# Gated delta rule on unnormalised keys and queries, with the norms as per-token scales and the decay rows loaded by DMA

## The edit

The token rows of q and k are no longer normed. The grams read the convolved columns (`cs`) as they are. The key's inverse norm enters through per-token scales (`sc`): one of beta times the norm for v, one of beta times its square for the lower matrix and, times exp(gc), for `kp`. The query's norm is left out, and its squared sum enters the epsilon under the root of the output's rms. The cumulative gate rows are formed once for all heads by nine matmuls, written to DRAM, and one row a head is loaded into all partitions; the decay matrix is exp(-|difference|), masked by GpSimd. `q_t`, the decayed query columns, is exp of that row times `cs`, made by GpSimd.

```diff
@@ SyncE
+            def load_gc(x):
+                wait(sp, mask_done, 14 * x)
+                sp.dma_start(lo_flat[:, 0:T], gc_dram[bass.ds(x, 1), :].to_broadcast([P, T])).then_inc(gc_in, 16)
...
+                    sp.wait_ge(g_rows_moved, 2)
+                    sp.dma_start(gc_dram, gc_rows).then_inc(gc_out, 16)
+                    sp.wait_ge(gc_out, 16)
+                    load_gc(0)
...
                     load(*unit(h, "v"), OFF_QKVB + 2 * D + (h + 1) * P)
+                    load_gc(h + 1)
@@ ScalarE
             def out_root(h):
-                act.wait_ge(o_sq, NT * h + NT)
-                nc.scalar.activation(ssq[:, 3, :, 1], ssq[:, 3, :, 0], ACT.Sqrt, scale=1.0 / P, bias=m.cst[:, C_EPS:C_EPS + 1]).then_inc(o_root, 1)
+                act.wait_ge(o_eps, h + 1)
+                nc.scalar.activation(ssq[:, 3, :, 1], ssq[:, 3, :, 0], ACT.Sqrt, scale=1.0 / P).then_inc(o_root, 1)
...
-                root(1)
-                root(2)
+                act.wait_ge(sum_sq, 3 * h + 3)
+                nc.scalar.activation(ssq[:, 1, :, 1], ssq[:, 0, :, 1], ACT.Sqrt, bias=m.cst[:, C_EPS:C_EPS + 1]).then_inc(rooted, 1)
                 take(h, "q", 0)
                 take(h, "q", 1)
-                for t in range(NT):
-                    turned(t)
+                act.wait_ge(gc_in, 16 * h + 16)
+                nc.scalar.activation(q_t[:, :], lo_flat[:, 0:T], ACT.Exp).then_inc(eg_done, 1)
+                act.wait_ge(eg_done, h + 1)
                 for x in range(3):
                     k, n = PARTS[x]
-                    act.wait_ge(clamp_done, 6 * h + 2 * x + 2)
-                    nc.scalar.activation(lo_t[0:n, 4 * x:4 * x + k, 0:n], lo_t[0:n, 4 * x:4 * x + k, 0:n], ACT.Exp, scale=-1.0).then_inc(decay_done, 1)
-                    nc.scalar.activation(qk_t[0:n, 4 * x:4 * x + k, 0:n], qk_t[0:n, 4 * x:4 * x + k, 0:n], ACT.Exp).then_inc(decay_done, 1)
+                    act.wait_ge(dist_done, 3 * h + x + 1)
+                    nc.scalar.activation(lo_t[0:n, 4 * x:4 * x + k, 0:n], qk_t[0:n, 4 * x:4 * x + k, 0:n], ACT.Exp).then_inc(decay_done, 1)
                     if x == 0:
                         take(h, "q", 2)
@@ VectorE
-                def norm(x):
+                def sums(x):
                     a, b = 4 * x, 4 * x + PARTS[x][0]
                     dve.wait_ge(squared, 3 * h + x + 1)
-                    nc.vector.tensor_reduce(ssq[:, 0, a:b, :], bt[:, a:b, 0:2, :], AX.X, ALU.add).then_inc(sum_sq, 1)
...
-                    nc.vector.tensor_tensor(qk, qk, ssq[:, 2, a:b, :].rearrange("p t (k o) -> p t k o", o=1).to_broadcast([P, b - a, 2, P]), ALU.mult).then_inc(normed, 1)
...
-                    nc.vector.tensor_tensor(orow[:, a:b, :], tok[:, a:b, 0, :], by_token(K_EGC)[:, a:b, :], ALU.mult).then_inc(qd_done, 1)
+                    nc.vector.tensor_reduce(ssq[:, 0, a:b, :], sqs[:, a:b, :, :], AX.X, ALU.add).then_inc(sum_sq, 1)
+
+                def scale_columns():
...
+                    nc.vector.tensor_scalar(sc[:, QE, :], ssq[:, 0, :, 0], EPS * P * P, EPS * EPS * P * P, ALU.mult, ALU.add)
...
+                    nc.vector.reciprocal(sc[:, RS, :], ssq[:, 1, :, 1]).then_inc(scales, 1)
...
+                    nc.vector.tensor_tensor(sc[:, BRS, :], sc[:, RS, :], col[:, K_BETA, :], ALU.mult).then_inc(scales, 1)
...
+                    nc.vector.tensor_tensor(sc[:, BP, :], sc[:, BRS, :], sc[:, RS, :], ALU.mult).then_inc(scales, 1)
...
+                    nc.vector.tensor_tensor(sc[:, BPE, :], sc[:, BP, :], col[:, K_EGC, :], ALU.mult).then_inc(scales, 1)
...
-                    nc.vector.tensor_scalar(lo_t[0:n, a:b, 0:n], dif[0:n, 0:k, 0:n], 0.0, None, ALU.max).then_inc(clamp_done, 1)
-                    nc.vector.tensor_scalar(qk_t[0:n, a:b, 0:n], dif[0:n, 0:k, 0:n], 0.0, None, ALU.min).then_inc(clamp_done, 1)
+                    nc.vector.scalar_tensor_tensor(out=d, in0=d, scalar=-1.0, in1=d, op0=ALU.mult, op1=ALU.min).then_inc(dist_done, 1)
...
+                dve.wait_ge(o_sq, NT * h + NT)
+                nc.vector.tensor_tensor(ssq[:, 3, :, 0], ssq[:, 3, :, 0], sc[:, QE, :], ALU.add).then_inc(o_eps, 1)
@@ GpSimd
-                nc.gpsimd.tensor_tensor(kp[:, :, :], tok[:, :, 1, :], by_token(K_BEGC), ALU.mult).then_inc(kp_done, 1)
+                nc.gpsimd.tensor_tensor(kp[:, :, :], tok[:, :, 1, :], by_scale(BPE), ALU.mult).then_inc(kp_done, 1)
...
+                pool.wait_ge(eg_done, h + 1)
+                nc.gpsimd.tensor_tensor(q_t[:, 0:LP], q_t[:, 0:LP], cs[:, 0, 0:LP], ALU.mult).then_inc(q_scaled, 1)
+                wait(pool, v_mm_s, 2 * h)
+                nc.gpsimd.tensor_tensor(wq[:, :, 1, :], q_t[:, LP:T].rearrange("p (b l) -> p b l", l=LS),
+                                        css[:, 0, :].rearrange("p (b l) -> p b l", l=LS), ALU.mult).then_inc(q_scaled, 1)
@@ TensorE
+                for t in range(TT):
+                    nc.tensor.matmul(m.ps[0:H, 2 + t // 4, t % 4 * P:t % 4 * P + P], g_t[:, t, :], tri, start=True, stop=True)
+                nc.tensor.matmul(m.ps[0:H, 4, 0:NS], g_t[0:NS, TT, :], m.cst[0:NS, C_TRI4:C_TRI4 + NS], start=True, stop=True).then_inc(g_rows_mm, 1)
...
                 def grams(i):
-                    pe.wait_ge(bt_moved, NT * h + (7 + i if i < 2 else min(2 * i + 2, NT)))
...
-                        mm = nc.tensor.matmul(out[:, :, 0:n], bt[:, t, 0, 0:n], bt[:, t, 0:2, 0:n], start=True, stop=True)
+                        src = cs[:, 0:2, t * P:(t + 1) * P] if t < TT else css[:, 0:2, :]
+                        mm = nc.tensor.matmul(out[:, :, 0:n], src[:, 1, :], src, start=True, stop=True)
...
                 piece(h, "q", 0)
                 piece(h, "q", 1)
-                for t in range(4):
-                    turn(t)
-                sums(0)
-                for t in range(4, NT):
-                    turn(t)
-                    if t in (5, 7, 8):
-                        piece(h, "q", 2, (t - 4) // 2 if t < 8 else 2, 3)
-                    if t == 6:
-                        sums(1)
-                sums(2)
                 grams(0)
                 grams(1)
+                piece(h, "q", 2)
+                grams(2)
+                grams(3)
                 piece(h, "z", 0)
-                grams(2)
                 piece(h, "z", 1, 0, 3)
-                grams(3)
                 grams(4)
```

More of the change, by code:

```diff
@@ L1126, with delta_heads @@
 GW = 32 + H
-def delta_heads(nc, m, w_in, w_next, oa_hi_dram, oa_lo_dram, oa_dram, o_dram, state, conv_prompt, conv_sample, delta_prompt, delta_sample):
+def delta_heads(nc, m, w_in, w_next, gc_dram, oa_hi_dram, oa_lo_dram, oa_dram, o_dram, state, conv_prompt, conv_sample, delta_prompt, delta_sample):
     with ExitStack() as ctx:
@@ L1144, in delta_heads @@
             sem(n) for n in ("padded", "conv", "silu", "tail", "tail_mm", "tail_moved", "tail_out"))
-        tok_mm, tok_moved, squared, sum_sq, rooted, rs_done, rs_q, normed = (
-            sem(n) for n in ("tok_mm", "tok_moved", "squared", "sum_sq", "rooted", "rs", "rs_q", "normed"))
+        tok_mm, tok_moved, squared, sum_sq, rooted, scales = (
+            sem(n) for n in ("tok_mm", "tok_moved", "squared", "sum_sq", "rooted", "scales"))
         vt_mm, vb_done, silu_v = sem("vt_mm"), sem("vb"), sem("silu_v")
[L1148 to L1151, removed]
+        staged, kp_done, kd_done, km_done, eg_done, q_scaled = (
+            sem(n) for n in ("staged", "kp", "kd", "km", "eg", "q_scaled"))
+        gc_in, diff_done, dist_done, decay_done, tri_done, gq_mm, low_done, qk_done = (
+            sem(n) for n in ("gc_in", "diff", "dist", "decay", "tri", "gq_mm", "low", "qk"))
+        g_rows_mm, g_rows_moved, gc_out, o_eps = (sem(n) for n in ("g_rows_mm", "g_rows_moved", "gc_out", "o_eps"))
         mask_done, p_mm, p_moved, u_turned, t_mm, t_moved, r_mm, u_done, w_mm, w_moved = (
@@ L1188, in delta_heads @@
         kd = sb("kd", [P, NT, P])
-        bt = sb("bt", [P, NT, 3, P])
+        sqs = sb("sqs", [P, NT, 2, P])
+        q_t = sb("q_t", [P, T])
+        sc = sb("sc", [P, 5, NT])
         lo_t = sb("lo_t", [P, NT, P])
@@ L1207, in delta_heads @@
         pp = sb("pp", [P, 2, 4, P])
-        dif = pp[:, 0, :, :]
         km = tt[0:NS, :, :, :].rearrange("p a b d -> p (a b) d")
@@ L1215, in delta_heads @@
         sts = sb("sts", [P, NB, P])
-        flat = bt[:, :, :, :].rearrange("p t k d -> p (t k d)")
-        g_x, g_na, g_lg = flat[0:GW, 0:T], flat[0:H, T:2 * T], flat[0:H, 2 * T:3 * T]
+        flat = sqs[:, :, :, :].rearrange("p t k d -> p (t k d)")
+        g_x, g_na, g_lg = flat[0:GW, 0:T], flat[0:H, T:2 * T], q_t[0:H, :]
+        gc_rows = g_lg
+        lo_flat = lo_t[:, :, :].rearrange("p t d -> p (t d)")
+        RS, BRS, BP, BPE, QE = range(5)
         flat = kp[:, 0:2, :].rearrange("p t d -> p (t d)")
@@ L1276, in tile, with gram_bank, by_scale @@
             return (P, slice(t * P, (t + 1) * P)) if t < TT else (NS, slice(0, NS))
-        def turn_bank(t):
-            return (4, 5, 2, 3)[t % 4]
+        def gram_bank(i):
```

(148 more changed lines are left out.)

## What the kernel has to compute

```python
c = silu(conv4(qkv));  q, k, v = split(c)
q = q * rsqrt(sum(q*q) + 1e-6);  k = k * rsqrt(sum(k*k) + 1e-6)      # per head and token
beta = sigmoid(b);  g = -exp(a_log) * softplus(a + dt_bias)
q = q * dk ** -0.5;  gc = cumsum(g)                                  # within a chunk
decay = exp(where(incl, gc[:, None] - gc[None, :], -inf))
lower = where(strict, (k * beta) @ k.T * decay, 0)
u, w = solve(I + lower, [v * beta, k * beta * exp(gc)])
qk = q @ k.T * decay
for each chunk:
    v_new = u - w @ S
    o = (q * exp(gc)) @ S + qk @ v_new
    S = S * exp(gc[-1]) + (k * exp(gc[-1] - gc)).T @ v_new
o = rmsnorm(o, norm_w) * silu(z)
```

## Where the time went without the edit

| | before |
|---|---|
| median of 3 runs (lowest to highest) | 3525.42 us (3525.02 to 3536.01) |
| profiled execution, its own time | 3538.03 us |
| profiled execution, span of the core | 3536.4 us |
| mean granted TensorE clock | 0.987 |
| TensorE matmul busy (PE) | 3431.3 us, 97% |
| weight load busy (PEld) | 3267.6 us, 92% |
| VectorE busy (DVE) | 1996.4 us, 56% |
| ScalarE busy (ACT) | 1498.3 us, 42% |
| GpSimd busy (POOL) | 764.1 us, 22% |
| delta stage | about 1660 to 2530 us, about 103 us a head |

### Profiler output for the unedited kernel

The page is one execution under the profiler, slowest core; times in us unless marked ns, Lnnn a source line. Parts: engine busy times, 40 slices in busy tenths (PEclk is TensorE's granted clock), DMA queues, the critical chain, the costliest instruction groups (busy, mean ns, idle before and its releaser), DMA issues. The chain is left out here.

```text
span 3536.4 us, 65039 instructions
## 1 busy us (share of the span) xinstructions
PE 3431.3 (97%) x25088; PEld 3267.6 (92%) x25088; DVE 1996.4 (56%) x3406; ACT 1498.3 (42%) x3103; POOL 764.1 (22%) x628
## 2 busy tenths in 40 slices
PE   7999999999999999998999999999999999999998
PEld 7999999988888888776999999999999899999998
DVE  6655556754555555543666656666442765556555
ACT  5222235545555455432544443444422732223444
POOL 3332311102122222000332233333001232331000
PEclk9999999999999999999999999999999999999999
DMA  4232246722222223597111110113332332233654
GB/s 161 77 88 73 76 154 207 235 84 74 67 67 67 68 73 93 180 368 265 28 44 44 43 31 24 37 44 129 128 99 79 104 91 73 77 87 126 207 192 140
DMA packets 350678, 380.32 MB, mean 108 GB/s; under 512 B 22356, under 2 KB 258974, under 8 KB 350254
## 3 DMA queue, kind: packets, MB, share of 16 engines
q1 hardware_dynamic: 340438, 343.42, 30.9%
q0 software_dynamic: 9888, 32.88, 2.6%
q10 hardware_dynamic: 84, 0.35, 0.0%
HBM read 301.20 MB, written 75.37 MB: 106 GB/s over the span
## 5 line engine op out<-in xcount | busy, mean ns | idle before, releaser
L670 PE MATMUL ps<-p_hi,w_hi 128*128 128x352 f32 x912 | 305.4, 335 | 3.1 <-PEq L120 1.4
L670 PE MATMUL ps<-p_hi,w_lo 128*128 128x352 f32 x912 | 294.3, 323 | 0.0
L670 PE MATMUL ps<-p_lo,w_hi 128*128 128x352 f32 x912 | 293.9, 322 | 0.0
L1954 PE MATMUL ps<-p_hi,w_hi 128*128 128x352 f32 x840 | 282.6, 336 | 0.4 <-DMA p_lo<-d_oa_lo 0.4
L1954 PE MATMUL ps<-p_hi,w_lo 128*128 128x352 f32 x840 | 278.5, 332 | 0.0
L1954 PE MATMUL ps<-p_lo,w_hi 128*128 128x352 f32 x840 | 278.0, 331 | 0.0
L670 PEld LDWEIGHTS ps<-p_hi,w_hi 128*128 128x128 f32 x912 | 172.8, 189 | 5.6 <-issue 2.6
L2796 PE MATMUL ps<-op_hid_hi,w_hi 128*128 128x384 f32 (+1 forms) x528 | 171.5, 325 | 3.9 <-DVE w_lo L2471 2.2
L2796 PE MATMUL ps<-f_hid_hi,w_hi 128*128 128x352 f32 x528 | 171.9, 326 | 1.9 <-DVE w_lo L2471 1.8
L670 PEld LDWEIGHTS ps<-p_lo,w_hi 128*128 128x128 f32 x912 | 173.0, 190 | 0.0
L670 PEld LDWEIGHTS ps<-p_hi,w_lo 128*128 128x128 f32 x912 | 172.2, 189 | 0.0
(11 more groups left out here) (685 smaller groups left out, 10833.5 us busy)
## 6 DMA issues: line engine op xcount, KB each, us to landing
w_raw<-in_ffn_w_out_dram SPq DMA_DIRECT2D x136, 256.0 KB, 3.3
w_raw<-in_w_in_dram SPq DMA_DIRECT2D x67, 512.0 KB, 3.9
sa_v<-in_cache_v_dram SPq DMA_DIRECT2D x120, 256.0 KB, 6.9
w_raw<-in_ffn_w_in_dram SPq DMA_DIRECT2D x48, 512.0 KB, 5.2
sa_k<-in_cache_k_dram SPq DMA_DIRECT2D x72, 256.0 KB, 5.5
f_s<-in_ffn_w_out_dram SPq DMA_DIRECT2D x64, 256.0 KB, 3.3
pair_s<-in_ffn_w_out_dram SPq DMA_DIRECT2D x64, 256.0 KB, 3.1
d_hid<-f_gb SPq DMA_DIRECT2D x44, 264.0 KB, 2.2
```

What stands on the lines that cost most here:

```text
L670: mm = nc.tensor.matmul(m.ps[:, bank, 0:CH], a[:, k, w], b[:, f, cols(c)], start=(f == 0 and i == 0), stop=(f == KT - 1 and i == 2))
L1954: mm = nc.tensor.matmul(m.ps[:, (k + c) % 2, 0:CH], a[:, k, f * P:(f + 1) * P], x[:, f, cols(c)], start=(j == 0), stop=(j == len(terms) - 1))
```

## Timing with the edit

New time over old: 0.9889, so faster.

| | before | after |
|---|---|---|
| median (lowest to highest) | 3528.18 us (3525.02 to 3536.01), 4 runs | 3493.35 us (3491.5 to 3496.3), 4 runs |
| profiled execution, its own time | 3538.03 us | 3496.3 us |
| profiled execution, span | 3536.4 us | 3494.6 us |
| mean granted TensorE clock | 0.987 | 0.990 |

The ratio is 0.9889 with a 95% interval of 0.9872 to 0.9906; by the medians it is 34.8 us less. A fourth run of the kernel before, at 3530.95 us, has raised its median from 3525.42 to 3528.18 us. The profiled executions are 41.8 us apart, and only 31.0 us of that lie in the stage that was changed. Its first matmul starts at 1660.93 us before and at 1653.40 us after, so 7.5 us stand ahead of it. The next stage's first matmul starts at 2523.65 and 2485.15 us, and the 3.3 us that are left stand behind it, in code that is the same in both.

What follows compares the result with a forecast made beforehand. The prediction took TensorE to set the end of the delta-rule stage. From 3525.4 us it took off 43 for removed instructions, added 2 for row sums and about 15 for waits: 3499 us, range 3483 to 3518.

Steps and rivals of the forecast that it cites:

- the forecast of a faster kernel: Whole kernel: 3499 us predicted, with chances of 0.88 faster, 0.08 the same and 0.04 slower.
- the new row sums: Start of the delta-rule stage: 18 short TensorE passes, added once, cost 2 us.
- TensorE's stream as the bound: Delta-rule stage: TensorE sets the end, so whatever leaves its stream shortens the kernel unless another engine comes too late.
- The price of what left: Each of 8 heads: transposes and decay sums 4.9 us, switches and projections some 0.5 us; 43 us in all.
- GpSimd's masks: Inverse's levels: TensorE arrives about 5 us earlier, masks perhaps 3 to 4; 1 to 2 us new idle time a head.
- The copies at the head's start: Head's opening: an extra VectorE step ahead of the output's root holds up the token copies another 0.3 us.
- The forecast's slower ending: Decay chain reaches GpSimd so late that each head waits over 7 us before the levels: about 3540 us; slower 0.04.

## Afterwards

### Why the forecast of a faster kernel came true, and where its sizes were off

**The cause.** The kernel got faster, 3493.35 us for 3528.18, because 45 TensorE passes a head, 27 transposes and 18 passes of decay sums, left a stage in which TensorE is busy for 792.5 of 800 us. With just these instructions put back into the changed kernel, results unread and VectorE and ScalarE as light as the change made them, it took 3525.46 us, a ratio of 0.9992 (0.9982 to 1.0002) to the kernel before. So 32.1 us of the gain come of taking these instructions out. All the rest of the change, the lighter VectorE and ScalarE with it, bought at most 6 us by that interval, and by the trace some 5 us over seven heads, less the 2 us of the new row sums.

**TensorE's stream as the bound: right.** The forecast took TensorE as the engine that sets the end of the stage. From 1700 to 2500 us it had waited 4.1 us for token copies and 0.4 us for masks, so what it no longer had to do shortened each head: 39.11 to 33.27 us from the head's start to the inverse's levels.

**The price of what left: nearly right.** The forecast took 27 transposes at 0.107 us, 18 passes at 0.112 us and 0.5 us for switches, 5.4 us a head. With only the transposes put back, the way to the levels grew by 3.15 us; with the sums as well, by another 2.31 us, together 5.46 us. The measured step of the change is 5.8 us in five heads; what the other 0.4 us are is not shown.

**GpSimd's masks: mechanism right, price too high.** The forecast said that two new GpSimd multiplications ahead of the masks would make the second level late by 1 to 2 us a head. Measured: 0.7 to 0.9 us in each of seven heads, 5.3 us in all, and the levels 0.7 us longer than before the change. Two sizes were off, both towards too late a mask. This is GpSimd after the change, in the fifth head:

```profile
2115.48 2.38 POOL L1879 TENSOR_TENSOR dl_q_t<-dl_q_t,dl_cs 128x1024 f32<-128x1024 f32 x1
2117.83 0.24 POOL L1881 TENSOR_TENSOR dl_wq<-dl_q_t,dl_css 128x32 f32<-128x32 f32 x1
...
2124.57 3.15 POOL L1908 TENSOR_TENSOR dl_kd<-dl_tok,dl_col 128x1152 f32<-128x1152 f32 x1
2127.69 5.07 POOL L1892 TENSOR_TENSOR dl_mk<-dl_lo_t,cst 128x512 f32<-128x512 f32 x4
```

The two multiplications take 2.6 us, not 3.5; scaled from the multiplication of 1152 columns in 3.15 us that the forecast started from, their 1056 columns would have been 2.9 us. And the masks came 5.2 us earlier in the head, not 3 to 4: the multiplication for `kd` started 38.7 us into the head before (1845.30, with the head's start at 1806.60) and 33.5 us after (2124.57, start at 2091.05), for a TensorE that was 5.8 us earlier. When the two multiplications were moved behind the last mask in seven of eight heads, the waits for masks vanished and the kernel took 3487.8 us, 5.6 us less.

**The copies at the head's start: wrong, and small.** The forecast had one more VectorE step ahead of the root of the output's rms hold up the token copies by 0.3 us a head, 2.4 us in all. TensorE's waits for them fell instead, from 4.1 to 3.4 us. ScalarE and VectorE after the change:

```profile
2091.60 1.28 ACT L1439 ACT_TABLE_LOAD   x1
2092.90 0.21 ACT L1439 ACTIVATE dl_ssq<-dl_ssq 128x9 f32<-128x9 f32 x1
```

```profile
2091.62 0.17 DVE L1854 TENSOR_TENSOR dl_ssq<-dl_ssq,dl_sc 128x9 f32<-128x9 f32 x1
```

The 0.17 us step runs under ScalarE's load of the root's table, which lasts until 2092.88 in any case. The root itself became shorter, 0.21 us for 0.30. It no longer reads a bias column; the root of the norms, which has the same shape and still reads one, still takes 0.30 us after the change.

**The last head: left out of the forecast.** The sum counted eight equal heads. From the start of the last head to its levels only 1.0 us was gained (40.24 to 39.21 us). There TensorE meets a load of the other branch's rows too early. The load is issued in four parts, and only when an earlier piece of TensorE's projection is through. The first part after the change, on SyncE's queue, and the wait on TensorE:

```profile
2397.15 2.95 SPq L1346 DMA_DIRECT2D p_hi<-d_oa_hi  x1
```

```profile
2411.03 0.40 PE L1960 MATMUL ps<-p_hi,w_hi 128*128 128x352 f32 x1 [3.56 <-DMA p_lo<-d_oa_lo]
...
2411.75 0.36 PE L1960 MATMUL ps<-p_lo,w_hi 128*128 128x352 f32 x1
2411.91 0.49 PE L1960 MATMUL ps<-p_hi,w_lo 128*128 128x352 f32 x1
2412.20 0.50 PE L1960 MATMUL ps<-p_hi,w_hi 128*128 128x352 f32 x1
```

From this issue to the end of the wait it is 13.9 us, and before the change it was 14.2 us (2442.02 to 2456.20 us). But TensorE reached the matmul that needs the rows 13.8 us after the issue before the change, and 10.3 us after it now. TensorE's waits for these rows are 3.8 us after the change, 3.8 us with the decayed queries made later, 1.4 us with the transposes put back, and gone with transposes and sums put back. The longer matmuls in the last rows are a drop of the clock, which took some 1.5 us more from this head.

**The sum.** In the profiled executions the first seven heads fell from 710.2 to 673.5 us, by 36.7 us. Five drops of the clock lie in them before and four after, so that 35.2 us or 5.0 a head are the change's own. The stage's opening, from its first matmul to its first head, grew from 46.9 to 50.4 us, of which the new row sums are 1.95 us (2 us forecast) and a drop of the clock 1.6 us. The last head and what follows gave 1.1 us: 1.0 us up to the levels, 3.2 us lost behind them with two drops of the clock, and 3.3 us gained behind the stage, in code that is the same.

The parts that the runs measured add up like this, as an estimate: eight heads at 5.7 us off are 45.6 us, the longer levels of seven heads give back 0.7 us each or 4.9 us, the load in the last head 3.5 us and the row sums 2 us, which leaves 35 us off. The forecast had 43 us off, 2 us for the row sums and 15 us back for waits, 26 us off in all. Its waits for masks and copies were put some 10 us too high, its price of the instructions 2 to 3 us too low, and the load at 3.5 us was not in it. The load that was left out hid 3.5 us of the other two errors. The forecast's slower ending, GpSimd's chain over 7 us late in every head, did not come near: the longest wait for a mask was 0.9 us.

**The clock did not decide it.** TensorE's granted clock drops now and then to its lower level, 1.2 GHz, for some 3 us. Stretches of four microseconds with one such drop before and one after:

```profile
1876.00:1880.00 4.00, 4.00 (x23) 3.94 (x23) 1.97 (x2) 0.49 (x3) 0.00 (x0) 0.72 0.05 11
```

```profile
2412.00:2416.00 4.00, 4.00 (x17) 4.00 (x16) 0.72 (x1) 0.00 (x0) 2.69 (x1) 0.59 0.02 8
```

The columns are the stretch, its length, the busy time and instructions of PE, PEld, DVE, ACT and POOL, then the mean granted clock (0.72 and 0.59), the DMA share and GB/s. TensorE is busy all through both stretches. The same recurrence over the chunks takes 34.33 us without a drop and 35.91 us with one, so a drop costs 1.6 us. There are five in the stage before and eight after: one in the opening, four in the second and third head, three in the last head. So the clock gave none of the gain; in these executions it took nearly 5 us. With that added, the 31.0 us by which the stage fell are 35.7 us at equal clock.

### What to carry to other kernels

Where one engine hardly rests, count its instructions in start-to-start distances. Here algebra that moves scales out of matrices and into per-token columns paid, though it moved work to an engine with idle time. Then look for what that engine will now reach too early, stage by stage and with the last pass of the loop by itself: here a chain with no slack gave back 0.7 us a head, and a load that lands 14 us after its issue took 3.5 us of the last head's gain. New work for a helper engine belongs behind what the bound engine waits for: moving two multiplications behind the masks was worth 5.6 us more by the medians, and 0.8 us a head in the trace.

### What the runs showed of the hardware

One VectorE instruction took nearly four times as long beside a GpSimd instruction. VectorE's two subtractions of the same shape after the change, then GpSimd's multiplication at that time:

```profile
2102.86 2.60 DVE L1707 TENSOR_TENSOR dl_qk_t<-dl_lo_t,dl_col 128x512 f32<-128x512 f32 x1
...
2106.11 0.68 DVE L1707 TENSOR_TENSOR dl_qk_t<-dl_lo_t,dl_col 128x512 f32<-128x512 f32 x1
```

```profile
2102.05 2.86 POOL L1872 TENSOR_TENSOR dl_kp<-dl_tok,dl_sc 128x1152 f32<-128x1152 f32 x1 [2.43 <-DVE dl_sc L1698]
```

The first lasts until 2105.46, 0.55 us past the end of GpSimd's at 2104.91, which is close to its 0.68 us alone: it seems to have stood still until GpSimd was through. The Trainium skill, "SBUF — State Buffer", section "SBUF: two separate sides", says that VectorE and GpSimd share a pair of ports as an exclusive lock, held for a whole instruction, when VectorE has two inputs in SBUF and GpSimd reads SBUF too. By that rule, the trace agrees. The version before subtracts from PSUM, so that only one input is in SBUF, and takes 0.68 us beside the same GpSimd multiplication:

```profile
1824.29 0.68 DVE L1705 TENSOR_TENSOR dl_pp<-ps,dl_col 128x512 f32<-128x512 f32 x1
```

```profile
1823.25 3.10 POOL L1871 TENSOR_TENSOR dl_kp<-dl_tok,dl_col 128x1152 f32<-128x1152 f32 x1 [4.44 <-DVE dl_tok L1688]
```

So the change made this VectorE step subject to GpSimd. TensorE's list of waits has none that comes of it.

The drops of the clock are the other thing. They fell in 1.6 us portions into one head or another of every profiled execution, so heads have to be compared at the same granted clock: 102.29 us against 95.53 would have credited the change with 6.8 us where 5.2 are its own.
